# Weight sums in tiles 1 and 2 instead of 2 and 3, and seven block products from tile 3 on

## The chip, the cores and the metric

The kernel runs on all 8 cores of one Trainium2 chip. Each core handles one stream of 8192 frames and one short "sample" stream of 16 frames; the cores exchange nothing. The metric is the device time of the slowest core in microseconds (us). A core has five engines with a program each: TensorE (PE in the rows; PEld is its weight load), VectorE (DVE), ScalarE (ACT), GpSimd (POOL) and SyncE (SP, which here only issues transfers). They meet through semaphores. POOL issues transfers too, on a queue of its own.

## What is computed

One layer of a streaming encoder, for 8192 frames of 1024 channels:

```python
z = x @ w_in + b_in                       # 1024 -> 512 (u) + 512 (a) + 512 (g)
v = a * sigmoid(g)
mix = concat(pool_mixer(u),               # trailing means over 2/4/8/16 frames, per-group map
             silu(layer_norm(conv31(v)))) # causal depthwise convolution, 31 taps
h = layer_norm(ALPHA * x + mix @ w_out + b_out)
y = layer_norm(ALPHA * h + relu(h @ w_up)**2 @ w_down)   # 1024 -> 4096 -> 1024
```

## The kernel before

**Tiles and blocks.** A core works through 16 tiles of 512 frames, numbered 0 to 15; tile 1 is the second one. The weights are 21 blocks of 1024x512, each 1 MB as bfloat16: b0 to b2 are w_in, b3 and b4 w_out, b5 to b12 w_up, b13 to b20 w_down. In tile i TensorE runs, in this order: the input projection of tile i+1 with b0, the output projection of tile i with b3 and b4, the rest of the input projection of tile i+1, the transposes of h, the up projection (b5 to b12, line 492) and the down projection (b13 to b20, line 510, `pe_down`). One block is 32 matmuls of 128x512.

**The ring.** A block passes through a ring of five buffers (`sb_wring`). `ring_order` lists the blocks in the order of use; a transfer into a buffer waits until the block before it in that buffer has been used (`wait_free`). SP reloads blocks from a scratch tensor `wscr` (`sp_reload`, line 1959).

**Where the scratch copy comes from.** The inputs are float32. The first time a block is used, POOL issues a transfer that casts it from `wblk` into the ring (`pool_cast`, line 1600), and SP stores the ring buffer to `wscr` (`sp_scratch`, line 1947) after waiting for that cast. Seven blocks, `LATE = (8, 10, 12, 14, 16, 18, 20)`, are cast a second time in tile 1 and stored only then. So in tile 1 the blocks b8, b10, ... b20 come by casts that stand in POOL's program, and the others by reloads on SP. In SP's program the store of b20 of tile 1 stands ahead of the first five reloads of tile 2 (b0, b3, b4, b1, b2).

**Weight sums.** From tile `W0` to tile 14 the down projection is done with seven products of half-size blocks in place of eight (`pe_product`, line 553): 7 products x 2 blocks x 2 row groups x 8 matmuls = 224 matmuls, against 2 x 4 blocks x 4 row groups x 8 = 256. The seven products need eight more blocks in `wscr` (21 to 28), which are sums of blocks of w_down. `WSUM` says in which tile which set is made: in its keys' tiles SP loads eight halves of blocks (0.5 MB each, `sp_wsum_in`, line 1979, with the homes M0, R0, R1, M1 for one half and H0, L, H1, P for the other), POOL subtracts them (`pool_wsum`, line 1790, 128x2048, four operations for each half) and stores the results (`pool_wsum_out`, line 1798). The homes are buffers that are otherwise in use at other times of the tile (`sb_tmp`, `sb_acc`, `sb_mix`, `sb_hT`, `sb_lnb`, `sb_ptmp`), so in the tile and the one behind it the instructions that use these buffers wait for the stores: the squares of the convolution, the last taps of two of its channel groups, the mean square, silu and the writes of hT.

**Order.** The order of each engine's work is written out by hand, the two queues' too. On POOL, tile i runs: normalisation of y of tile i-1, the windows of tile i+1, then

```python
for c in range(4):
    if i in WSUM and c == 2:
        pool_wsum(i, 0)
    pool_h(i, c)                        # lines 1744, 1748, 1751
    if i == 1 and c % 2 == 0:
        pool_late(14 + c)               # casts of b14 and b16
if i == 1:
    pool_late(18)
if i in WSUM:
    pool_wsum(i, 1)
if nx:
    for c in range(4):
        pool_x1(nx, c)                  # line 1724
...
if i == 1:
    pool_late(20)
```

On SP, the half H1 is loaded behind the store of the block that comes two places before b18, that is b16.

Of the kernel before, what the change touches and what calls it, by code (L numbers as in the profile page):

```python
# [99 lines left out]

SEQ7 = (13, 14, 15, 16, 23, 24, 25, 26, 21, 22, 27, 28, 19, 20)
NSCR = 29
W0 = 4

WSUM = {2: 0, 3: 1}


def seven(t, n_ptiles):
    return t != "s" and W0 <= t < n_ptiles - 1

# [15 lines left out]
def emit(n_ptiles, known):  # L126
# [30 lines left out]
    with stack:  # L157
# [639 lines left out]
        def act_prep(t, c):  # L797
            T = TW(t)
            if c == 0:
                if not smp(t) and t - 1 in WSUM:  # L800
                    act.wait_ge(s_ts["M0"], t - 1)
                    act.wait_ge(s_ts["M1"], t - 1)
                act.wait_ge(s_v, tmp_of[n_glu[0] - 1])
                if n_prep:
                    act.wait_ge(s_qb, (n_prep[-1], 2))
                n_prep.append(t)
            act.wait_ge(*conv_of(t, c))
            act.e.activation(out=tmps[c][:, 0:T], in_=A(t)[:, c, 0:T], func=AF.Square).then_inc(s_cq.h, s_cq.tick((t, c)))  # L808
# [39 lines left out]
        def act_mean_sq(t):  # L848
# [3 lines left out]
            else:  # L852
                act.wait_ge(s_lnA, ln_before(t))
            if not smp(t) and t - 1 in WSUM:
                act.wait_ge(s_ts["L"], t - 1)
# [13 lines left out]
        def act_silu(t, c):  # L869
# [3 lines left out]
            if before(t) is not None and wino(t - 1):  # L873
                act.wait_ge(s_dn, (t - 1, "w", 7, 1))
            if not smp(t) and t - 1 in WSUM:
                act.wait_ge(s_ts["R1"], t - 1)
# [18 lines left out]
        def act_hT(t, p):  # L895
            T = TW(t)
            if not smp(t) and t - 1 in WSUM:
                act.wait_ge(s_ts["H0"], t - 1)
# [51 lines left out]
        def act_ynorm(t, c):  # L950
            n, s = ROWS(t), stat2[SC(t, c)]
            act.wait_ge(s_m2, (t, c))
            x = xrow(t, c)
            act.e.activation(out=x[0:n, :], in_=x[0:n, :], func=AF.Identity, bias=s[0:n, 16:17],  # L954
                             scale=s[0:n, 15:16]).then_inc(s_xn.h, s_xn.tick((t, c)))
# [7 lines left out]
        def act_program():  # L963
# [43 lines left out]
            for i in tiles:  # L1007
# [31 lines left out]
                for mc in range(32):  # L1039
# [4 lines left out]
                    if POST(i) and mc in POST_ACT:  # L1044
                        act_ynorm(i - 1, POST_ACT[mc])
                    if mc == (31 if i in WSUM else 26):
                        act_prep(nx, 0)
# [56 lines left out]
        def dve_taps(t):  # L1104

            for pair in ((0, 1), (2, 3)):
                for k in range(KC):
                    for c in pair:
# [16 lines left out]
                        else:  # L1125
                            dve.wait_ge(s_tap, (t, c, k - 1))
                            dve.wait_ge(s_mixc, (t - 1, c))
                            if c > 1 and wino(t - 1):
                                dve.wait_ge(s_dn, (t - 1, "w", 7, 1))
                            if c > 1 and t - 1 in WSUM:  # L1130
                                dve.wait_ge(s_ts["R0"], t - 1)
# [1037 lines left out]
```

## Time and profile before

| what | value |
|---|---|
| median of 3 timed runs | 2468.32 us |
| lowest and highest of them | 2441.48 and 2891.42 us |
| profiled execution, its time | 2422.71 us |
| its span (slowest core, core 2) | 2421.7 us |
| spans of the 8 cores | 2412.4 to 2421.7 us |
| TensorE, busy share of the span | 97% |
| VectorE, GpSimd, ScalarE | 84%, 67%, 47% |

The span runs from the first to the last instruction of a core; 1.0 us lies around it. All rows below are of core 2 of the profiled execution, and their times count from the start of its span. A tile is counted from the first matmul that uses its b0: tile 1 begins at 276.93, tile 2 at 437.57, tile 3 at 584.83, tile 4 at 732.09 us.

### The profile page before, as it was taken

How to read it: one execution, taken by the hardware profiler on the slowest of the kernel's cores; microseconds unless marked ns; L12 is line 12 of the kernel's file. 1: busy time of each engine (PE TensorE's matmuls, PEld its weight loads, DVE VectorE, ACT ScalarE, POOL GpSimd, SP SyncE). 2: the span in 40 equal slices, each digit the busy share in tenths (PEclk: the TensorE clock that was granted, in tenths of full speed). 3: DMA queues.
4: the chain of work that ended last, by engine and by line, in shares of the span. 5: the costliest groups of instructions: out<-in, count | busy, mean ns of one | idle time of the engine just before them, and what ended most of it. 6: DMA issues, size and time to landing. Idle time of an engine off the chain costs nothing.

```text
span 2421.7 us, 40637 instructions; the slowest of 8 cores (2412.4 to 2421.7 us)
## 1 busy us (share of the span) xinstructions
PE 2359.1 (97%) x11566; PEld 1102.1 (46%) x11788; DVE 2024.9 (84%) x3399; ACT 1149.0 (47%) x1764; POOL 1633.5 (67%) x1144
## 2 busy tenths in 40 slices
PE   8899998999999999999999999999999999999898
PEld 3345443444444444444444444444444444444363
DVE  5877787797978979899898989989898998989803
ACT  2553361553626446263644626354462736456370
POOL 5755174497796949586794958678594867859460
PEclk9999999999999999999999999999999999999999
DMA  9779599696886766777666677766667777666653
GB/s 184 183 151 205 164 218 245 191 301 202 252 276 193 245 241 220 270 237 256 224 239 234 225 262 235 267 214 247 230 229 255 238 268 224 237 225 218 217 183 106
DMA packets 93194, 545.66 MB, mean 225 GB/s; under 512 B 12433, under 2 KB 14737, under 8 KB 37681
## 3 DMA queue, kind: packets, MB, share of 16 engines
q1 hardware_dynamic: 73442, 458.02, 55.3%
q0 software_dynamic: 19536, 85.04, 16.4%
q8 instruction: 101, 1.65, 0.3%
q14 instruction: 115, 0.94, 0.1%
HBM read 523.93 MB, written 64.21 MB: 243 GB/s over the span
## 4 chain that ended last, share of the span: by engine, by line
PE 92%; DMA 3%; issue 2%; POOL 1%; DVE 1%; ACT 1%; DVEq 0%; ACTq 0%; POOLq 0%; SPq 0%
PE bank L492 35%; PE bank L553 21%; PE bank L361 13%; PE bank L510 9%; PE bank L455 8%; DMA sb_wring<-wblk 1%; PE bank L470 1%; PE bank L592 1%; DMA sb_wring<-wscr 1%; PE bank L400 1%; PE bank L575 1%; POOL sb_acc L1673 0%; PE bank L388 0%; PE bank L610 0%; DVE sb_xrt L1263 0%
## 5 line engine op out<-in xcount | busy, mean ns | idle before, releaser
L1123 DVE SCALAR_TENSOR_TENSOR bank<-sb_vext,sb_params,bank 128x512 f32<-128x512 f32 x1740 | 1153.8, 750 | 0.0
L492 PE MATMUL bank<-sb_hT,sb_wring 128*128 128x512 bf16 x3818 | 842.0, 379 | 6.0 <-DMA sb_wring<-wblk 1.3
L492 PEld LDWEIGHTS bank<-sb_hT,sb_wring 128*128 128x128 bf16 x3904 | 381.9, 98 | 462.0 <-issue 4.0
L553 PE MATMUL bank<-sb_wring,sb_rb 128*128 128x512 bf16 x2072 | 457.8, 379 | 2.1
L923 ACT ACTIVATE sb_rtmp<-bank 128x512 f32<-128x512 f32 (+1 forms) x525 | 307.2, 585 | 201.5 <-PE bank L492 197.8
L933 ACT ACTIVATE sb_rb<-sb_rtmp 128x512 bf16<-128x512 f32 (+1 forms) x524 | 324.9, 620 | 49.0 <-ACT sb_rtmp L923 1.1
L361 PE MATMUL bank<-sb_xT,sb_wring 128*128 128x512 bf16 x1408 | 322.0, 382 | 1.7
L553 PEld LDWEIGHTS bank<-sb_wring,sb_rb 128*128 128x128 bf16 x2112 | 206.7, 98 | 249.2
L510 PE MATMUL bank<-sb_wring,sb_rb 128*128 128x512 bf16 x1096 | 245.0, 382 | 7.3 <-DMA sb_wring<-wscr 5.5
L455 PE MATMUL bank<-sb_wring,sb_mix 128*128 128x512 bf16 x1000 | 225.6, 382 | 1.9 <-ACT sb_mix L878 0.3
L808 ACT ACTIVATE sb_tmp<-sb_acc 128x512 f32<-128x512 f32 x64 | 38.2, 622 | 381.4 <-DVE sb_acc L1132 340.2
L361 PEld LDWEIGHTS bank<-sb_xT,sb_wring 128*128 128x128 bf16 x1440 | 139.8, 98 | 161.6 <-issue 4.7
L1804 POOL TENSOR_TENSOR sb_xrt<-sb_xrt,sb_hT 128x512 f32<-128x512 f32 x22 | 28.0, 1273 | 257.9 <-DVE sb_hT L1380 257.9
L1724 POOL TENSOR_TENSOR sb_xrt<-sb_xrt,sb_row 128x1024 f32<-128x1024 f32 x64 | 154.0, 2438 | 46.5 <-DMA sb_xrt<-xp 46.4
L510 PEld LDWEIGHTS bank<-sb_wring,sb_rb 128*128 128x128 bf16 x1120 | 109.7, 98 | 139.1 <-issue 10.5
L1757 POOL TENSOR_TENSOR sb_xrt<-sb_xrt,sb_row 128x1024 f32<-128x1024 f32 x60 | 142.1, 2369 | 26.6 <-ACT sb_xrt L954 26.2
L1748 POOL TENSOR_TENSOR sb_xrt<-sb_xrt,sb_row 128x1024 f32<-128x1024 f32 x64 | 151.2, 2362 | 9.6 <-POOL sb_xrt L1744 0.2
L1751 POOL TENSOR_TENSOR sb_xrt<-sb_xrt,sb_row 128x1024 f32<-128x1024 f32 x64 | 151.1, 2361 | 9.5 <-POOL sb_xrt L1748 0.6
L455 PEld LDWEIGHTS bank<-sb_wring,sb_mix 128*128 128x128 bf16 x1024 | 100.7, 99 | 123.4 <-issue 5.3
L1736 POOL TENSOR_TENSOR sb_stat<-sb_stat,sb_mhalf 128x1 f32<-128x1 f32 (+1 forms) x65 | 37.3, 579 | 177.1 <-DVE sb_stat L1403 176.9
L1759 POOL TENSOR_TENSOR sb_xrt<-sb_xrt,sb_row 128x1024 f32<-128x1024 f32 x60 | 145.4, 2423 | 8.6
L947 ACT ACTIVATE sb_rb<-sb_xrt,sb_stat 128x1024 bf16<-128x1024 f32 x60 | 74.2, 1238 | 143.9 <-DVE sb_stat L1282 143.9
(198 smaller groups left out, 2656.8 us busy)
## 6 DMA issues: line engine op xcount, KB each, us to landing
sb_wring<-wscr SPq DMA_DIRECT2D x371, 1024.0 KB, 6.6
sb_xrt<-xp SPq DMA_DIRECT2D x64, 512.0 KB, 9.8
yp<-sb_xrt POOLq DMA_DIRECT2D x60, 512.0 KB, 4.7
sb_wring<-wblk POOLq DMA_DIRECT2D x21, 1024.0 KB, 17.1
wscr<-sb_wring SPq DMA_DIRECT2D x18, 1024.0 KB, 13.3
sb_xT<-xpt POOLq DMA_DIRECT2D x15, 1024.0 KB, 14.0
sb_xrt<-wblk POOLq DMA_DIRECT2D x4, 1024.0 KB, 14.6
wscr<-sb_xrt SPq DMA_DIRECT2D x3, 1024.0 KB, 8.4
```

The costliest lines, as they stand in the source:

```text
L361: mm = pe.e.matmul(o[:, 0:T], w[:, k, j * 128:(j + 1) * 128], x[:, k, 0:T], start=k == 0, stop=k == 7)
L455: mm = pe.e.matmul(o[0:n, :], MIX(t)[:, k, c * 128:c * 128 + n], w[:, k, :], start=k == 0, stop=k == 7)
L492: mm = pe.e.matmul(out, w[:, k, i * 128:(i + 1) * 128], HT(t)[:, k, 0:T], start=k == 0, stop=k == 7)
L510: mm = pe.e.matmul(o[0:n, :], rb[:, m, c * 128:(c + 1) * 128], w[:, k, :], start=qd == 0 and k == 0, stop=qd == 3 and k == 7)
L553: mm = pe.e.matmul(o[:], a, w[:, k, :], start=frees is not None and q + k == 0, stop=q == 1 and k == 7, skip_group_check=frees is None)
L923: act.e.activation(out=r[:, 0:n], in_=BK.of[("up",) + key][:, 0:n], func=AF.Relu).then_inc(s_relu.h, s_relu.tick(key))
L933: act.e.activation(out=out, in_=r[:, 0:n], func=AF.Square).then_inc(s_rb.h, s_rb.tick(rt_of[k]))
L1123: dve.e.scalar_tensor_tensor(out=o[:], in0=src, scalar=wk, in1=o[:], op0=ALU.mult, op1=ALU.add).then_inc(s_tap.h, s_tap.tick((t, c, k)))
L1724: pool.e.tensor_tensor(out=x[0:n, :], in0=x[0:n, :], in1=rows[4][0:n, :], op=ALU.add).then_inc(s_x1.h, s_x1.tick((t, c)))
L1748: pool.e.tensor_tensor(out=x[0:n, :], in0=x[0:n, :], in1=rows[0][0:n, :], op=ALU.mult).then_inc(s_h.h, s_h.tick((t, c, 1)))
L1751: pool.e.tensor_tensor(out=x[0:n, :], in0=x[0:n, :], in1=rows[1][0:n, :], op=ALU.add).then_inc(s_h.h, s_h.tick((t, c)))
L1759: pool.e.tensor_tensor(out=x[0:n, :], in0=x[0:n, :], in1=rows[3][0:n, :], op=ALU.add).then_inc(s_y.h, s_y.tick((t, c)))
```

## The change

Two tables of numbers change: the first tile with seven products goes from 4 to 3, and the tiles in which the two sets of sums are made go from 2 and 3 to 1 and 2.

```diff
-W0 = 4
-
-WSUM = {2: 0, 3: 1}
+W0 = 3
+
+WSUM = {1: 0, 2: 1}
```

Tile 3 gets the program that tile 4 had, tiles 4 to 14 keep theirs (tile 4 gets that of tile 5), and tile 3 makes no sums. Tile 1, which has the seven casts of the late blocks, now makes sums as well. TensorE's program differs in tile 3 alone, where 256 matmuls of line 510 become 224 of line 553. The other engines' programs differ in tiles 1 to 4; it shows at three places.

The first place is on POOL in tile 1, from the second `pool_h` to the cast of b16 (`sb_wring4<-wblk`). Before:

```order
L1751 TENSOR_TENSOR sb_xrt<-sb_xrt,sb_row1 128x1024
L1744 TENSOR_SCALAR sb_xrt<-sb_xrt,sb_stat12 128x1024
L1748 TENSOR_TENSOR sb_xrt<-sb_xrt,sb_row0 128x1024
L1751 TENSOR_TENSOR sb_xrt<-sb_xrt,sb_row1 128x1024
L1600 DMA sb_wring4<-wblk 128x4096
```

After:

```order
L1790 TENSOR_TENSOR sb_tmp<-sb_acc,sb_tmp 128x2048
L1790 TENSOR_TENSOR sb_acc<-sb_mix,sb_acc 128x2048
L1798 DMA wscr<-sb_tmp 128x2048
L1790 TENSOR_TENSOR sb_mix<-sb_mix,sb_tmp 128x2048
L1798 DMA wscr<-sb_acc 128x2048
L1790 TENSOR_TENSOR sb_tmp<-sb_tmp,sb_mix 128x2048
L1798 DMA wscr<-sb_mix 128x2048
L1798 DMA wscr<-sb_tmp 128x2048
L1744 TENSOR_SCALAR sb_xrt<-sb_xrt,sb_stat12 128x1024
L1748 TENSOR_TENSOR sb_xrt<-sb_xrt,sb_row0 128x1024
L1751 TENSOR_TENSOR sb_xrt<-sb_xrt,sb_row1 128x1024
L1600 DMA sb_wring4<-wblk 128x4096
```

The first half of the sums, four operations and four stores, now stands between the second and the third `pool_h`, ahead of the cast of b16.

The second place is further on in POOL's tile 1, from the cast of b18 (`sb_wring0`) to that of b20 (`sb_wring3`). Before it read as follows; the rows of line 1724 are the sums of the next tile's input with its bias:

```order
L1600 DMA sb_wring4<-wblk 128x4096
L1744 TENSOR_SCALAR sb_xrt<-sb_xrt,sb_stat13 128x1024
L1748 TENSOR_TENSOR sb_xrt<-sb_xrt,sb_row0 128x1024
L1751 TENSOR_TENSOR sb_xrt<-sb_xrt,sb_row1 128x1024
L1600 DMA sb_wring0<-wblk 128x4096
L1724 TENSOR_TENSOR sb_xrt<-sb_xrt,sb_row4 128x1024 x4
L1600 DMA sb_wring3<-wblk 128x4096
```

After, from the cast of b18 on:

```order
L1600 DMA sb_wring0<-wblk 128x4096
L1790 TENSOR_TENSOR sb_hT<-sb_lnb,sb_hT 128x2048
L1790 TENSOR_TENSOR sb_lnb<-sb_hT,sb_lnb 128x2048
L1798 DMA wscr<-sb_hT 128x2048
L1790 TENSOR_TENSOR sb_hT<-sb_hT 128x2048
L1798 DMA wscr<-sb_lnb 128x2048
L1790 TENSOR_TENSOR sb_ptmp<-sb_ptmp,sb_hT 128x2x1024
L1798 DMA wscr<-sb_hT 128x2048
L1798 DMA wscr<-sb_ptmp 128x2x1024
L1724 TENSOR_TENSOR sb_xrt<-sb_xrt,sb_row4 128x1024 x4
L1600 DMA sb_wring3<-wblk 128x4096
```

The second half of the sums now stands between the cast of b18 and the four rows of line 1724, and with both halves ahead of it the cast of b20 is the last of POOL's tile 1.

The third place is on SP in tile 1, from the store of b14 (`wscr<-sb_wring1`) to the first reload of tile 2 (b0 in `sb_wring4`). Before:

```order
L1947 DMA wscr<-sb_wring1 128x4096
L1959 DMA sb_wring2<-wscr 128x4096
L1947 DMA wscr<-sb_wring4 128x4096
L1959 DMA sb_wring1<-wscr 128x4096
L1947 DMA wscr<-sb_wring0 128x4096
L1947 DMA wscr<-sb_wring3 128x4096
L1959 DMA sb_wring4<-wscr 128x4096
```

After:

```order
L1947 DMA wscr<-sb_wring1 128x4096
L1979 DMA sb_ptmp<-wscr 128x2x1024
L1959 DMA sb_wring2<-wscr 128x4096
L1979 DMA sb_hT<-wscr 128x2048
L1947 DMA wscr<-sb_wring4 128x4096
L1979 DMA sb_hT<-wscr 128x2048
L1959 DMA sb_wring1<-wscr 128x4096
L1947 DMA wscr<-sb_wring0 128x4096
L1947 DMA wscr<-sb_wring3 128x4096
L1959 DMA sb_wring4<-wscr 128x4096
```

Three of the eight half loads (P, H0, H1) now stand in this stretch; the second `sb_hT` row, H1, comes directly behind the store of b16 (`wscr<-sb_wring4`), which waits for the cast of b16. The other five stand earlier in tile 1.

## Rows read from the trace of the kernel before

**Rows 1.** TensorE's waits over the whole span: waiter, releaser, us in total, times, longest.

```profile
PE bank L510 <- DMA sb_wring<-wscr: 5.5, 1, 5.5
PE bank L492 <- DMA sb_wring<-wblk: 1.3, 1, 1.3
```

**Rows 2.** Stretches of tiles 1 to 4: busy us of PE, PEld, DVE, ACT, POOL; clock; DMA.

```profile
276.93:437.57 160.64, 151.54 (x707) 69.58 (x721) 123.19 (x207) 70.11 (x105) 86.81 (x65) 0.98 0.85 217
437.57:584.83 147.26, 146.52 (x693) 67.73 (x706) 121.89 (x200) 67.87 (x102) 116.39 (x70) 1.00 0.78 243
584.83:732.09 147.26, 146.52 (x694) 67.72 (x707) 123.87 (x204) 69.32 (x105) 116.84 (x71) 1.00 0.79 243
732.09:872.44 140.35, 139.66 (x663) 64.61 (x674) 127.47 (x215) 71.71 (x108) 96.23 (x65) 1.00 0.71 237
```

**Rows 3.** TensorE in tile 1, in order of time: start, us, line, count [idle before].

```profile
352.19 20.88 PE L492 MATMUL bank<-sb_hT,sb_wring 128*128 128x512 bf16 x94 [1.26 <-DMA sb_wring<-wblk]
...
380.41 20.88 PE L510 MATMUL bank<-sb_wring,sb_rb 128*128 128x512 bf16 x94 [0.43 <-DMA sb_wring<-wblk]
406.77 20.17 PE L510 MATMUL bank<-sb_wring,sb_rb 128*128 128x512 bf16 x78 [5.48 <-DMA sb_wring<-wscr]
...
437.57 7.07 PE L361 MATMUL bank<-sb_xT,sb_wring 128*128 128x512 bf16 x32
```

**Rows 4.** Two stretches of tile 1, with the granted clock behind POOL's column.

```profile
400.00:410.00 10.00, 4.52 (x14) 1.56 (x13) 9.79 (x16) 0.00 (x0) 0.00 (x0) 0.78 1.01 196
410.00:420.00 10.00, 9.95 (x41) 4.31 (x41) 6.66 (x11) 1.44 (x3) 0.00 (x0) 0.88 1.04 307
```

**Rows 5.** POOL in tile 1, in order of time: third pool_h, three casts, line 1724.

```profile
371.32 1.20 POOL L1744 TENSOR_SCALAR sb_xrt<-sb_xrt,sb_stat 128x1024 f32<-128x1024 f32 x1
...
377.47 0.60 POOL L1600 DMA_DIRECT2D sb_wring<-wblk  x1
...
384.26 0.60 POOL L1600 DMA_DIRECT2D sb_wring<-wblk  x1
384.89 9.26 POOL L1724 TENSOR_TENSOR sb_xrt<-sb_xrt,sb_row 128x1024 f32<-128x1024 f32 x4
394.92 0.57 POOL L1600 DMA_DIRECT2D sb_wring<-wblk  x1 [0.77 <-PE bank L510]
```

**Rows 6.** The casts of line 1600 from 300 to 440 us, issue to landing.

```profile
DMA to landing us min/median/max: 12.7/16.0/21.8
```

**Rows 7.** POOL in tile 2, which has sums before the change, in order of time.

```profile
520.42 4.07 POOL L1790 TENSOR_TENSOR sb_tmp<-sb_acc,sb_tmp 128x2048 bf16<-128x2048 bf16 x1
...
538.90 1.20 POOL L1744 TENSOR_SCALAR sb_xrt<-sb_xrt,sb_stat 128x1024 f32<-128x1024 f32 x1
...
545.07 1.20 POOL L1744 TENSOR_SCALAR sb_xrt<-sb_xrt,sb_stat 128x1024 f32<-128x1024 f32 x1
...
555.25 4.07 POOL L1790 TENSOR_TENSOR sb_lnb<-sb_hT,sb_lnb 128x2048 bf16<-128x2048 bf16 x1
...
569.67 11.81 POOL L1724 TENSOR_TENSOR sb_xrt<-sb_xrt,sb_row 128x1024 f32<-128x1024 f32 x4
```

**Rows 8.** Half-block loads of tile 2: H0 and H1 (median); all eight, to landing.

```profile
sb_hT<-wscr SPq DMA_DIRECT2D x2, 512.0 KB, 12.4
...
DMA to landing us min/median/max: 10.3/17.3/23.4
```

**Rows 9.** SP in tile 1: reload of b11; stores of b16, b18, b20; reloads behind.

```profile
330.35 0.32 SPq L1959 DMA_DIRECT2D sb_wring<-wscr  x1
...
392.01 0.32 SPq L1947 DMA_DIRECT2D wscr<-sb_wring  x1
...
401.90 10.89 SPq L1947 DMA_DIRECT2D wscr<-sb_wring  x2
413.47 60.98 SPq L1959 DMA_DIRECT2D sb_wring<-wscr  x10
```

**Rows 10.** The first reload of tile 2, issued at 413.47: KB, us to landing.

```profile
sb_wring<-wscr SPq DMA_DIRECT2D x1, 1024.0 KB, 13.8
```

## The prediction

> **What bounds the kernel now.** I read the table of busy shares first: TensorE is busy for 97% of the span, so the question is where it waits. The view of its waits [rows 1] answers that: over the whole span no wait for a weight transfer is longer than 5.5 us, and the stretches [rows 2] show in which tile it is. Tiles 2 and 3 last 147.26 us each to the hundredth, with sums made in both, and tile 4, the first with seven products, 140.35. These tiles are TensorE's own pace: VectorE is the next, at 122 to 127 us. Tile 1 is the odd one: 160.64 us with the busiest transfers (share 0.85 over the tile, 1.01 and 1.04 in the two stretches of [rows 4]). In its order of time [rows 3] TensorE stops three times for a block: 1.26 us for b10, 0.43 for b14 (both casts), 5.48 for the reload of b17. So in tile 1, and only there, the end is set by transfers, and the change puts eight loads, eight operations and eight stores into it.
>
> A second thing is to be seen behind the 5.48 us: the granted clock is 0.78 and 0.88 in the next two stretches [rows 4], a mix of full and half clock (2.4 and 1.2 GHz). From 406.77 to 437.57 TensorE works without a wait [rows 3] on four blocks and the two matmuls of the statistics, 130 matmuls; at 6.91 / 32 = 0.216 us each ([rows 2], below) they need 28.1 us and took 30.8. So 2.7 us are lost to the clock behind such a wait.
>
> **What the change removes.** Tile 3 gets tile 4's program: 32 matmuls fewer. Tile 3 now takes 147.26 and tile 4 140.35 [rows 2], so the gain is 6.91 us. VectorE is no bound in such a tile (127.47 of 140.35). It drops the sums from tile 3, which cost TensorE nothing there (tiles 2 and 3 at 147.26 with them, though the transfers had shares of 0.78 and 0.79). Nothing else becomes shorter by itself.
>
> **What it adds on POOL in tile 1.** POOL waits for nothing before its second pool_h ends at 371.32 [rows 5]; its windows and pool_h hang on ScalarE and VectorE, not on the late blocks, so I keep that time. The last load that the first half needs, M1, stands right behind the reload of b11, which goes out at 330.35 [rows 9]; the longest half load of tile 2 took 23.4 [rows 8], so it is there by 355. Then:
>
> First half of the sums: from 520.42 to 538.90 in tile 2 [rows 7], that is 18.5 us. It ends at 389.8.
> Third pool_h: 371.32 to 377.47, 6.15 us [rows 5]; the cast of b16 goes out at 396.0, not at 377.47. The cast of b18 goes out 6.8 us later, at 402.7, not at 384.26.
>
> The casts of tile 1 land 12.7 to 21.8 us after issue, median 16.0 [rows 6]. The one of b16 has the four stores of sums (2 MB) ahead of it in POOL's queue, so I take 17: b16 lands at 413. TensorE is ready for it at 380.41 + 2 x 6.9 = 394.2 (b14 and b15, one block being 32 x 0.216 us; [rows 3]). No work covers this wait, since everything of the down projection is in order: it stands for some 19 us and loses 2.7 to the clock. The wait for b17 and its clock (5.48 + 2.7) go away in exchange, as b17's reload has landed by 413. From there b16 to b19 and the two matmuls of the statistics: 4 x 6.9 + 0.4 + 2.7 = 30.8, as now from b17 to b20, to 443.8.
>
> VectorE is behind the same wait: its sums of y's first half need b16, the remaining taps stand behind them, and the statistics, in the middle of b19, behind these. Today TensorE finds them ready [rows 3]. It will come to them 5.5 us sooner after b16 than now (8.2 us at b17 are gone, 2.7 come), so they may be late by that much; b20's wait (below) covers it.
>
> **What it adds on SP.** SP's program waits for the cast of b16 before it stores it (392.01 [rows 9]), and the load of H1 is queued behind that store: it goes out at 413. H0 and H1 took 12.4 us in tile 2 [rows 8], so H1 lands at 425. POOL has done the first operation of the second half by then (402.7 + 0.6 + 4.1) and waits. From the second operation to the end of the half POOL takes 569.67 - 555.25 = 14.4 us [rows 7]: 439.8. The four rows of line 1724 take 9.26 in tile 1 [rows 5] and 11.81 in tile 2 [rows 7]; I take the nearer, tile 1's: 449.1. Only now the cast of b20 goes out, not at 394.92: 54 us later. By then the other transfers of the tile are nearly done, and I take 14 us, near the low end of [rows 6]: 463. Ready since 443.8, TensorE waits 19 us, runs b20 in 6.9 and loses 2.7 again: 472.6.
>
> The shortest cast of this tile took 12.7 us [rows 6]. The Trainium skill, DMA: Bandwidth & Descriptors, section "Anatomy of one DMA — SWDGE (gpsimd) path", gives for a transfer that POOL issues about 2.0 us and the bytes over 436 GB/s, which for the 2 MB of float32 that a cast reads is 6.8 us by estimate; the sum would come to 2445 us. The row is nearly twice that, so I go by the row.
>
> Behind SP's store of b20 stand the five reloads of tile 2. The first follows about 1 us behind the store of b20, as 413.47 does now (401.90 + 10.89 is its end; [rows 9]), so at 464; it took 13.8 us among full queues [rows 10] and needs less among empty ones: I take 10, 474, for a TensorE that is ready at 472.6. So tile 2 begins at 474 instead of 437.57 [rows 3]: 36.4 us late. Its output projection needs b3 and b4 6.9 us later, and these are next in the same queue; I count nothing for them, and 5 us at the upper end.
>
> **Edits that I cost at nothing.** ScalarE's squares and mean square, the last taps of VectorE and silu wait for the stores of sums in tile 1. The first half's stores go out by 391, and the last taps cannot run before b16, at 413. The mean square waits for a store that goes out near 433 (425 + 2 x 4.1), and the statistics come near 440; what follows from it is wanted by the output projection at 481, so even a store as slow as the slowest half load, 23.4 [rows 8], is covered by b20's wait. Without that cover it would cost up to 433 + 23.4 - 440 = 16 us. The writes of hT in tile 2 come about 28 us into it, long after the second half's stores. Tiles 2 and up have the queues that tiles 3 and up had.
>
> **The sum.** +36.4 in tile 1, -6.91 in tile 3, nothing in between can take back a delay of TensorE, as it waits for nothing there: +29.5. The profiled execution took 2422.71 (its span 2421.7 and 1.0 around it): 2452 us.
>
> Bounds, by the nearest rows. Three landings follow one another on the path (b16, H1, b20; 17 + 12 + 14 = 43 us in my sum), with 14.4 and line 1724 in between. Low: 12.7, 10.3 and 12.7 [rows 6, 8], 36 in all, 7 us less: 2445. High: 21.8, 23.4 and 21.8, 11.81 for line 1724, and the 5 us for tile 2's blocks: 24 + 2.5 + 5 more, and the first reload hidden (-1.4): 2482. A gain is excluded by these rows unless the first cast is not late at all.
>
> **How that stands to the timed runs.** The three timed runs lie 19, 46 and 469 us above the profiled execution. The lowest would put the changed kernel at 2471, the median at 2498. A measurement of this kernel can hardly tell less than 2%, 49 us, from no change; the forecast is +1.2%.
>
> **Rivals.**
>
> *The sums hide in tile 1 as they do in tiles 2 and 3.* For it: there the same loads and stores, at a share of 0.78, cost TensorE nothing [rows 2]. Then the 6.91 is gained, 2416, and the 8.2 at b17 may go too, if its reload meets other traffic: 2408. Against it: in tiles 2 and 3 no block hangs on POOL. Here the cast of b16 would have to be issued before the sums; at 396.0 its issue alone is later than TensorE's need at 394.2. 0.05.
>
> *Transfers decide more than the order.* Tile 1's transfers are full before 8 MB are added, 1.01 and 1.04 where I could see [rows 4]. The tile had 0.85 of 160 us. At tile 2's cost for sums, bounded by its whole share (0.78 x 147 = 115 against 0.71 x 140 = 100, though tile 4 reloads 6 MB more for its products), 8 MB are 15 to 30 us. If they are added to the chain instead of filling its gaps, each of the three landings goes to its longest row: the upper sum, 2482, and with one more wait like b17's (8.2) 2490. It decides where the three landings together take 20 us more than my 43, since 49 us are 2%. Against it: the chain leaves 19 + 19 us of TensorE's waits for the transfers to drain. 0.13, and this is the case with slower by over 2%.
>
> *The change doesn't do what it says:* tile 3 with seven products right behind a tile with sums takes 147 rather than 140, for a product's block that comes too late. Then 2459. Tile 4 was in the same place behind tile 3 and ran at its pace [rows 2]. 0.04.
>
> **How the numbers follow.** My forecast, 2445 to 2472, has 0.78 and is the likeliest at 2452; the rivals have 0.05, 0.13 and 0.04. The range runs from 2434, leaving out the faster rival, to 2492, over both forms of the second rival and over the level of the lowest timed run (2471). Faster by over 2%: 0.01; within 2%: 0.86; slower by over 2%: 0.13.
>
> **What would show it.** In the profile after: tile 1 near 197 us and tile 3 at 140.35; in TensorE's waits two of 15 to 25 us for a cast (line 510, `sb_wring<-wblk`) and none for b17; POOL waiting between the first and the second operation of the second half for a transfer into `sb_hT`; the cast of b20 issued near 449; the first reload of tile 2 directly behind it landing, at 463. I am wrong if the cast of b16 lands before 400, if the two waits are under 10 us, or if a wait shows up in tiles 2 to 14.

## The result, and the profile after

The changed kernel took 2482.66 us (median of 4 runs, 2477.77 to 2498.13), the kernel before 2454.90 in the same comparison: a ratio of 1.0215, interval 1.0135 to 1.0295. In each of its runs one or two pairs of cores had a lower granted clock, in the profile 0.81 from 173 to 333 us, which begins before the two programs differ; the comparison was therefore made again (below) and gave 1.0144, interval 1.0122 to 1.0167, or +35 us. The forecast was +29.5, or 1.2%.

The view of the cores shows the pair, here cores 4 and 5, against the other six, which ended at 2441.5 to 2450.7 us (2412.4 to 2421.7 for eight cores before):

```profile
core 1: 2450.7 us, clock 0.986
...
core 4: 2476.7 us, clock 0.974
core 5: 2472.2 us, clock 0.974
```

Everything below is core 1, one of the six. Its stretches of tiles 1, 2 and 3 (columns as in [rows 2]):

```profile
275.20:473.75 198.55, 158.82 (x730) 70.64 (x727) 143.79 (x212) 70.46 (x105) 123.76 (x82) 0.91 0.78 204
473.75:621.01 147.26, 147.25 (x706) 67.72 (x707) 119.95 (x195) 69.24 (x103) 116.16 (x69) 1.00 0.86 261
621.01:761.36 140.35, 140.35 (x675) 64.61 (x674) 128.01 (x215) 70.44 (x106) 96.37 (x65) 1.00 0.70 235
```

Tiles 2 and 3 are what was forecast (tile 2 takes 147.3 us on three of the six cores, 148.8 to 148.9 on the others), so the time is in tile 1. Tile 1 lasts 192.7 to 198.5 us on the six cores, and lasted 152.8 to 161.4 on the eight before. TensorE in it, in order of time, as in [rows 3]:

```profile
368.22 16.39 PE L492 MATMUL bank<-sb_hT,sb_wring 128*128 128x512 bf16 x64 [10.28 <-DMA sb_wring<-wscr]
391.72 30.68 PE L510 MATMUL bank<-sb_wring,sb_rb 128*128 128x512 bf16 x128 [7.10 <-DMA sb_wring<-wscr]
423.17 17.43 PE L510 MATMUL bank<-sb_wring,sb_rb 128*128 128x512 bf16 x80 [0.77 <-DMA sb_wring<-wscr]
455.58 0.59 PE L434 MATMUL bank<-sb_lnb,sb_ones_bf 128*128 128x512 bf16 x1 [14.99 <-DVE sb_lnb L1217]
...
464.73 8.75 PE L510 MATMUL bank<-sb_wring,sb_rb 128*128 128x512 bf16 x32 [3.60 <-DMA sb_wring<-wblk]
473.75 7.07 PE L361 MATMUL bank<-sb_xT,sb_wring 128*128 128x512 bf16 x32 [0.27 <-issue]
```

The two long waits for casts are not there. In their place stand three others: 10.28 us for the reload of b11, 7.10 for that of b13, and 14.99 for VectorE's sums ahead of the statistics. (On three of the six cores b16 is waited for too, 3.68 to 9.86 us.) Yet tile 2 begins at 473.75, where the forecast had 474. POOL's rows (as [rows 5] and [rows 7]) show why:

```profile
369.69 4.06 POOL L1790 TENSOR_TENSOR sb_tmp<-sb_acc,sb_tmp 128x2048 bf16<-128x2048 bf16 x1
...
394.26 0.61 POOL L1600 DMA_DIRECT2D sb_wring<-wblk  x1
...
425.74 4.06 POOL L1790 TENSOR_TENSOR sb_hT<-sb_lnb,sb_hT 128x2048 bf16<-128x2048 bf16 x1 [23.16 <-DMA sb_hT<-wscr]
431.29 4.07 POOL L1790 TENSOR_TENSOR sb_lnb<-sb_hT,sb_lnb 128x2048 bf16<-128x2048 bf16 x1 [1.49 <-DMA sb_hT<-wscr]
...
435.89 4.07 POOL L1790 TENSOR_TENSOR sb_hT<-sb_hT 128x2048 bf16<-128x2048 bf16 x1
...
440.50 3.84 POOL L1790 TENSOR_TENSOR sb_ptmp<-sb_ptmp,sb_hT 128x2048 bf16<-128x2048 bf16 x1
...
445.66 9.22 POOL L1724 TENSOR_TENSOR sb_xrt<-sb_xrt,sb_row 128x1024 f32<-128x1024 f32 x4
454.83 0.56 POOL L1600 DMA_DIRECT2D sb_wring<-wblk  x1
```

The cast of b16 is issued at 394.26 (forecast 396.0) and that of b20 at 454.83 (449.1); it landed 9.8 us later, at 464.6 (463). The first reload of tile 2 went out at 465.1 and landed at 473.4.

These rows also show that POOL's long wait, 23.16 us, is for H0, ahead of the first operation of the second half; H1, ahead of the second, cost 1.49. SP issued H0 at 402.81 only. It stands there behind the reload of b17, and this reload has to wait until b12, which was in the same buffer, has been stored. The store of b12, issued at 366.59, and the load of H0 took, from issue to landing:

```profile
wscr<-sb_wring SPq DMA_DIRECT2D x1, 1024.0 KB, 35.8
sb_hT<-wscr SPq DMA_DIRECT2D x1, 512.0 KB, 22.7
```

Before, on core 2, the store of b12 took 15.8.

**The reloads.** The reload of b11, issued at 328.89, and that of b13, issued at 352.39, each behind half loads, took:

```profile
DMA to landing us min/median/max: 39.1/39.1/39.1
...
DMA to landing us min/median/max: 39.0/39.0/39.0
```

Before, on core 2, they took:

```profile
DMA to landing us min/median/max: 23.6/23.6/23.6
...
DMA to landing us min/median/max: 17.8/17.8/17.8
```

The seven casts, on POOL's queue, hardly changed (16.0 in the median of [rows 6]):

```profile
DMA to landing us min/median/max: 9.8/17.6/21.9
```

So it is what shares SP's queue that is late. The Trainium skill, DMA: Bandwidth & Descriptors, section "Queues, rings and completion order", says that each DMA engine goes round between the queues that have work for it; by that rule a backlog costs its own queue most, and the trace agrees.

**VectorE.** Its six additions ahead of the statistics (lines 1217 and 1224) took 0.68 us each before, as in the first and last of the six on core 2:

```profile
412.96 0.69 DVE L1217 TENSOR_TENSOR sb_lnb<-sb_acc 128x512 f32<-128x512 f32 x1
...
415.97 0.68 DVE L1224 TENSOR_TENSOR sb_lnb<-sb_tmp 128x512 bf16<-128x512 f32 x1
```

After, on core 1:

```profile
434.07 1.83 DVE L1217 TENSOR_TENSOR sb_lnb<-sb_acc 128x512 f32<-128x512 f32 x1
435.83 4.70 DVE L1224 TENSOR_TENSOR sb_tmp<-sb_tmp 128x512 f32<-128x512 f32 x1
440.45 4.45 DVE L1217 TENSOR_TENSOR sb_lnb<-sb_lnb,sb_acc 128x512 f32<-128x512 f32 x1
444.82 0.68 DVE L1224 TENSOR_TENSOR sb_tmp<-sb_tmp 128x512 f32<-128x512 f32 x1
445.42 10.02 DVE L1217 TENSOR_TENSOR sb_lnb<-sb_lnb,sb_acc 128x512 bf16<-128x512 f32 x1
455.36 0.68 DVE L1224 TENSOR_TENSOR sb_lnb<-sb_tmp 128x512 bf16<-128x512 f32 x1
```

Laid beside POOL's rows, the additions of 4.70 and 4.45 us run beside one operation of line 1790 each (435.89 and 440.50), and that of 10.02 beside the streak of four of line 1724 (445.66 to 454.88). The six last 22.0 us in place of 3.7.

### The profile page after: what moved, and what is told of

Read it like the earlier page. It is cut to its first block, busy times and chain, and to the rows that moved or that the text cites. A ratio compares the mean times of both kernels' runs of the same rounds, so it can differ in the third digit from the quotient of the medians.

```text
span 2476.7 us, 40659 instructions; the slowest of 8 cores (2441.5 to 2476.7 us)
## 1 busy us (share of the span) xinstructions
PE 2383.8 (96%) x11535; PEld 1106.1 (45%) x11756; DVE 2050.4 (83%) x3411; ACT 1150.0 (46%) x1766; POOL 1654.6 (67%) x1156
## 4 chain that ended last, share of the span: by engine, by line
PE 87%; DMA 5%; POOL 3%; issue 2%; DVE 2%; ACT 1%; DVEq 0%; POOLq 0%; ACTq 0%; SPq 0%
PE bank L492 33%; PE bank L553 23%; PE bank L361 13%; PE bank L455 8%; PE bank L510 6%; DMA sb_wring<-wblk 2%; DMA sb_hT<-wscr 1%; DMA wscr<-sb_wring 1%; PE bank L470 1%; PE bank L592 1%; PE bank L400 1%; PE bank L575 1%; POOL sb_acc L1673 0%; POOL sb_xrt L1724 0%; DVE sb_xrt L1263 0%
## 5 line engine op out<-in xcount | busy, mean ns | idle before, releaser
L1333 DVE TENSOR_TENSOR sb_xrt<-bank,sb_xrt 128x512 f32<-128x512 f32 x32 | 22.0, 688 | 156.7 <-PE bank L510 145.0
## 6 DMA issues: line engine op xcount, KB each, us to landing
sb_xT<-xpt POOLq DMA_DIRECT2D x15, 1024.0 KB, 14.7
```

## The experiments

Two theories stood at first. *Order*: the sums ahead of the casts on POOL, and H1 behind b16's store, set the end. *Transfers*: 8 MB more on full queues set it, whatever the order. VectorE's long additions made a third. The first four kernels ran on a chip where the kernel before took 2533.87 us and TensorE's clock dipped in later tiles as well, so their waits and tile 1 are compared among themselves. The diffs are against the changed kernel unless the text names another; `...` marks lines left out.

**The sums alone,** without the earlier seven products:

```diff
-W0 = 3
+W0 = 4
```

> One part of the change alone: the sums in tiles 1 and 2, but seven products from tile 4 on as before. All theories: tile 1 as in the changed kernel (193 to 199 us on undisturbed cores), tile 3 back at 147.26 us, spans 6.9 us longer than the changed kernel's 2441 to 2451. If the seven products of tile 3 cost something elsewhere, the spans are less than 6.9 us longer.

Tile 1 took 193.5 to 201.5 us (median 195.9). The loss belongs to the sums; the products of tile 3 have no part in it. Tile 3 was not back at 147.26 but at 149.3 to 150.3, on this chip with its dips of the clock. On core 0 VectorE's six additions took 0.69 us each, and there the two forecast waits, for b16 and b20, did stand, at 10.5 and 17.1:

```profile
412.25 26.66 PE L510 MATMUL bank<-sb_wring,sb_rb 128*128 128x512 bf16 x112 [10.48 <-DMA sb_wring<-wblk]
459.93 9.44 PE L510 MATMUL bank<-sb_wring,sb_rb 128*128 128x512 bf16 x32 [17.14 <-DMA sb_wring<-wblk]
```

**The casts first:** b16's ahead of the first half, b18's and b20's ahead of the second.

```diff
                     if i in WSUM and c == 2:
+                        if i == 1:
+                            pool_late(16)
                         pool_wsum(i, 0)
...
                     pool_late(18)
+                    pool_late(20)
                 if i in WSUM:
                     pool_wsum(i, 1)
...
-                if i == 1:
-                    pool_late(20)
```

> The changed kernel with the three casts moved ahead of the sums on POOL in tile 1: b16 ahead of the first half, b18 and b20 ahead of the second. Nothing is left out. Theory A (order: the casts queued behind the sums on POOL, and what SP queues behind them, set the end of tile 1): b20 no longer waits, tile 1 falls from about 197 us on the undisturbed cores to 165 to 172, and the spans from about 2449 to 2417 to 2424. Theory B (volume: 8 MB more in full queues, in whatever order): the waits for the reloads of b11 and b13 (10 and 7 us) stay and new ones come behind them, tile 1 stays over 188. Theory C (VectorE's sums for the statistics are held up while POOL works through its own two-input operations, 11 to 15 us of TensorE's wait): that wait stays and now counts, tile 1 near 180.

The wait for b20 went on every core, yet tile 1 still took 183.0 to 197.0 us (median 192.2, against 195.9 in the run above). On four cores the statistics, 16.4 to 17.8 us late, stood in its place; core 0:

```profile
456.38 0.58 PE L434 MATMUL bank<-sb_lnb,sb_ones_bf 128*128 128x512 bf16 x1 [17.75 <-DVE sb_lnb L1217]
```

On core 5, where five of the six additions took 0.7 us, that wait was absent, and tile 1 took 183.0. On cores 6 and 7 a reload, b17's, was waited for 9.7 and 9.3 us instead. So the order alone does not set the end.

**VectorE's running sums in PSUM.** All but the first two additions then read one operand from a bank of PSUM.

```diff
             a, q = csum[:, 0:T], tmps[0][:, 0:T]
+            q0 = q
+            if t == 2:
+                a, q = C[0][:], C[1][:]
...
-            dve.e.tensor_tensor(out=q if c < 3 else qbuf[:, 0:T], in0=q, in1=tmps[c][:, 0:T],
+            dve.e.tensor_tensor(out=q if c < 3 else qbuf[:, 0:T], in0=q0 if c == 1 else q, in1=tmps[c][:, 0:T],
```

> The changed kernel with VectorE's running sums ahead of the statistics of tile 2 kept in PSUM, so that four of its six operations have one input from SBUF and one from PSUM, not two from SBUF. Theory C: VectorE's six operations take under 12 us in place of 21, and TensorE's wait for the statistics falls from 11 to 15 us to under 6. Theory A: tile 1 hardly changes all the same (193 to 199 us), since the cast of b20 is what ends last; the wait moves to b20. If the statistics set the end, tile 1 falls by 6 to 9 us. If VectorE's slowness there is not from the two SBUF inputs, its operations stay at 21 us.

The statistics' wait fell to 0 to 5.5 us, and the one for b20 rose to 9.5 to 17.6: tile 1 at 194.5 to 201.6, unchanged. Core 4:

```profile
440.75 0.58 PE L434 MATMUL bank<-sb_lnb,sb_ones_bf 128*128 128x512 bf16 x1 [3.72 <-DVE sb_lnb L1222]
457.11 10.02 PE L510 MATMUL bank<-sb_wring,sb_rb 128*128 128x512 bf16 x31 [9.62 <-DMA sb_wring<-wblk]
```

With the casts first the statistics come last, and with the statistics early the cast does. Each hides the other; neither edit by itself moved the median of tile 1 by more than 4 us.

**No loads in tile 1:**

```diff
+                if t == 1:
...
+                    x = y = one
...
         def sp_wsum_in(t, k):
...
+            if t == 1:
+                return
```

> The changed kernel with the eight half loads of tile 1 left out; POOL's eight operations of tile 1 take constants in place of the blocks (so the first set of sums holds zeros), at the same places and with the same stores. Theory A: the waits for H0 and H1 on POOL go (25 us), the cast of b20 goes out near 431 and not near 455, tile 1 falls by about 20 to 177; b16 is waited for by 12 us or more, since it is cast as late as before and TensorE comes sooner. Theory B: the waits for b11 and b13 fall under 3 us each, and tile 1 falls by those 17 us and no more. Both can hold; told apart by whether the wait for b16 takes the place of those for b11 and b13.

This kernel stores wrong sums, so it is of use for its times alone. The waits for b11 and b13 vanished, and tile 1 took 168.7 to 171.5 us on six cores (177.2 and 179.2 on two that began it late). Core 3's waits in the down projection and behind it:

```profile
403.71 26.02 PE L510 MATMUL bank<-sb_wring,sb_rb 128*128 128x512 bf16 x112 [4.93 <-DMA sb_wring<-wblk]
434.73 7.07 PE L510 MATMUL bank<-sb_wring,sb_rb 128*128 128x512 bf16 x32 [1.11 <-DMA sb_wring<-wblk]
```

The wait for b16 was 3.4 to 8.5 us, not the 12 or more expected. The cast of b20 went out at 425.7 on core 3, and VectorE's sums were in time, 0.7 us late on one core. So the loads are worth some 25 us in the median, 195.9 against 171.0, with the order left as it is (some of it is POOL's operations, which took 3.6 us each on constants in place of 4.07): by the queue ahead of b11 and b13, and by POOL's wait for H0 and H1, which makes b20 late and brings POOL's later operations beside VectorE's additions.

The next four ran together, on a chip where the kernel before took 2431.12 us.

**The early half loads behind the reloads,** POOL's order as in the change:

```diff
         WSUM_AT = {4: ("M0", "R0"), 5: ("R1",), 6: ("M1",), 8: ("L",), 11: ("P",), 12: ("H0",), 13: ("H1",)}
+        WSUM_AT1 = {6: ("M0", "R0", "R1"), 8: ("M1", "L"), 11: ("P",), 12: ("H0",), 13: ("H1",)}
...
-                        for home_of in WSUM_AT.get(k, ()):
+                        for home_of in (WSUM_AT1 if i == 1 else WSUM_AT).get(k, ()):
```

> The five early half loads of tile 1 moved behind reloads on SP's queue (M0, R0, R1 behind b11's, M1 and L behind b13's), the order of POOL unchanged. Theory (POOL's order sets the end, and the waits for b11 and b13 are hidden before it): those two waits fall from 17 us together to under 6, but b16's cast is issued as before near 394 us or later, the waits for b16, the statistics or b20 grow by as much, and tile 1 stays at 192 to 202 us. Rival (the queue set the end): tile 1 shorter by the two waits, 176 to 184.

b11's wait went and b13's stayed at 4.7 to 9.7, more than expected. Tile 1: 190.9 to 201.2 us (median 193.4), near what the theory of order had; the wait for b16 grew to 5.4 to 14.3. POOL still waited 15.5 to 23.1 us for H0. Core 1:

```profile
412.19 26.53 PE L511 MATMUL bank<-sb_wring,sb_rb 128*128 128x512 bf16 x112 [10.93 <-DMA sb_wring<-wblk]
449.69 0.58 PE L435 MATMUL bank<-sb_lnb,sb_ones_bf 128*128 128x512 bf16 x1 [10.97 <-DVE sb_lnb L1218]
```

On core 4 VectorE added before POOL (six times 0.68 us), and TensorE then waited for b20 itself:

```profile
467.95 9.42 PE L511 MATMUL bank<-sb_wring,sb_rb 128*128 128x512 bf16 x31 [21.51 <-DMA sb_wring<-wblk]
```

**Casts first and sums in PSUM** (the diffs above, both):

> The cast of b16 ahead of the first half, those of b18 and b20 ahead of the second half, and VectorE's running sums of tile 1's second group in PSUM, both in one kernel. Theory (two paths side by side, POOL's order and VectorE's sums, each hiding behind the other, with the waits for b11 and b13 ahead of both): the waits for b20's cast and for the statistics both fall under 5 us, those for the reloads of b11 and b13 stay at some 17 us together, and tile 1 lasts 176 to 186 us instead of 193 to 202. Rival 1 (the transfers set the end whatever the order): another reload comes late by as much, and tile 1 stays above 190. Rival 2 (only POOL's order counted): tile 1 as with the casts alone ahead, 191 to 197 on most cores.

Neither b20 nor the statistics held TensorE longer than 3.4 us, and tile 1 fell to 177.6 to 188.1 us on six cores; 191.7 and 194.6 on cores 6 and 7, which waited 7.5 and 10.5 for the reload of b17 as well, as rival 1 has it. But tile 2 rose from 147 to 150 to 164. Core 4 of this kernel, at the two early reloads and in tile 2:

```profile
366.24 15.63 PE L492 MATMUL bank<-sb_hT,sb_wring 128*128 128x512 bf16 x62 [9.24 <-DMA sb_wring<-wscr]
392.71 43.67 PE L510 MATMUL bank<-sb_wring,sb_rb 128*128 128x512 bf16 x189 [10.84 <-DMA sb_wring<-wscr]
...
464.01 5.87 PE L361 MATMUL bank<-sb_xT,sb_wring 128*128 128x512 bf16 x16 [7.69 <-DVE sb_xrt L1338]
```

**All three edits:**

> All three: casts ahead of the sums, VectorE's sums in PSUM, and the five early half loads behind the reloads. Theory (three causes, each hiding the others): waits for b11 and b13 under 6 us together, statistics and b20 under 5, tile 1 165 to 175 us, within 10 of the kernel before; with tile 3 shorter by 6.91 the kernel is within 3 us of the one before plus what is left, 0 to 8 us slower. Rival (8 MB more cost transfer time wherever they stand): other blocks are late by some 15 us, tile 1 at 180 or more.

Tile 1 was 179.8 to 182.6 us on every core, the rival's figure: b13 was waited for 13.9 to 17.4, and on seven cores b19 for 1.2 to 6.5 more. Tile 2 took 153 to 169. The ratio was 1.0087, interval 1.0058 to 1.0116, the lowest ratio taken here, and still slower than the kernel before. What is late in tile 2 is told by ScalarE on core 0, in its step behind the statistics (line 857 of the change):

```profile
461.47 0.60 ACT L858 ACTIVATE sb_lnb<-bank 128x512 f32<-128x512 f32 x1 [30.02 <-DMA wscr<-sb_lnb]
```

It waits for the store of the second half's L, whose buffer it overwrites. VectorE waits behind it, and the second half of y behind that.

**Casts first and sums in PSUM, without the loads** (the three diffs):

> As the kernel with casts first and sums in PSUM, but without the eight half loads of tile 1: POOL subtracts a constant from itself in their place, so the sums that are stored are wrong and only the work on POOL and the eight stores remain. Theory: what the loads cost is the waits for b11, b13 and what follows them, so tile 1 is at 156 to 164 us, the kernel before's, and the sums' operations and stores cost nothing once the casts stand ahead. Rival (stores and POOL's operations cost transfer or port time by themselves): 167 to 172, as without loads in the order of the change.

Tile 1: 164.4 to 181.1 us, median 168.8, nearer the rival; the waits are for b18, 1.5 to 12.9 on seven cores, and on three for b13, 7.8 to 14.7. Tile 2 was back at 147.3 on six cores. Against a median of 185.3 with the loads, these cost 16.5 us in tile 1 and the late store in tile 2. Against 156.2 before, stores and operations cost another 13; what makes b13 and b18 late without the loads is not settled. The kernel without loads in the order of the change had a median of 171.0, on another chip: without the loads, the other two edits are worth about 2 us.

**The change again, and two more repairs,** with a kernel before at 2424.43 us:

> The changed kernel once more, with more rounds and on one chip with the three that follow it in this study. The sum of the prediction gives +29.5 us on a core whose clock is not held down, that is a ratio of 1.012 (1.010 to 1.017), tile 1 at 191 to 199 us and tile 3 at 140.35. Rival (the change costs the 2.2% of the first comparison by itself): 1.020 to 1.025, with tile 1 as before and the rest of the time somewhere in tiles 2 to 15.

Ratio 1.0144; tile 1 took 190.6 to 203.3 us (median 199.1, at the upper end of what was expected) and tile 3 140.35, as the sum has it, not the rival. Core 3, where VectorE added before POOL, has the wait that was forecast:

```profile
468.90 8.70 PE L510 MATMUL bank<-sb_wring,sb_rb 128*128 128x512 bf16 x32 [22.05 <-DMA sb_wring<-wblk]
```

Next, against the kernel with all three edits, line 1724's rows ahead of the second half and PSUM in the next tile as well:

```diff
+                if i == 1:
+                    for c in range(4):
+                        pool_x1(nx, c)
                 if i in WSUM:
                     pool_wsum(i, 1)
...
-            if t == 2:
+            if t in (2, 3):
```

> The kernel with all three edits, and two more for what came late in tile 2: the four sums of the next input with its bias stand ahead of the second half, where POOL waits for a load anyway, and VectorE's sums go to PSUM in the next tile too. Theory (each repair uncovers what stood next in the same two queues): tile 1 stays near 181 us, its b13 wait at 14 to 17; in tile 2 the waits for line 1338's operand and for the statistics go, and tile 2 falls from 153 to 169 us to 147 to 150; span 2425 to 2434 us. Rival (the late transfers of tile 1 are simply carried on): tile 2 stays above 153 with other waits.

The theory failed: tile 2 took 166.7 to 170.0 us on every core, and the ratio was 1.0137 (1.0114 to 1.0160). The wait for the operand stayed (7.99 us on core 1), so POOL's late rows were not its cause. The trace of core 1 shows the chain to the store of L: POOL issued it at 446.55, behind the operations that had waited for H0 and H1; it took 13.0 us; ScalarE went on at 459.68, and VectorE came to the operand that TensorE waits for at 466.48. No kernel here moved that store by itself. And VectorE met POOL's streak, this time in tile 2. VectorE on core 1, the second addition still with two operands from SBUF:

```profile
598.47 0.70 DVE L1223 TENSOR_TENSOR bank<-sb_acc 128x512 f32<-128x512 f32 x1
599.08 9.93 DVE L1230 TENSOR_TENSOR bank<-sb_tmp 128x512 f32<-128x512 f32 x1
608.92 0.69 DVE L1223 TENSOR_TENSOR bank<-bank,sb_acc 128x512 f32<-128x512 f32 x1
```

and POOL there:

```profile
599.21 9.23 POOL L1730 TENSOR_TENSOR sb_xrt<-sb_xrt,sb_row 128x1024 f32<-128x1024 f32 x4
```

Against this last kernel, with nothing of the sums ahead of b13's reload:

```diff
-        WSUM_AT1 = {6: ("M0", "R0", "R1"), 8: ("M1", "L"), 11: ("P",), 12: ("H0",), 13: ("H1",)}
+        WSUM_AT1 = {8: ("M0", "R0", "R1", "M1", "L"), 11: ("P",), 12: ("H0",), 13: ("H1",)}
```

> The same, with all five early half loads behind the reload of b13, so that nothing of the sums stands ahead of b11 or b13. Theory (8 MB more cost transfer time wherever they stand once the queues are full): b13's wait falls under 5 us, but b15's, b17's or b19's reload, which the loads now delay, comes late by 8 us or more, and tile 1 stays at 176 to 184. Rival (it is only the place in the queue): no reload is late by more than 5 us, tile 1 at 163 to 170 us, and the kernel within 3 us of the kernel before.

b13's wait fell to 0 to 2.7 us, and b15's, which had been short, was 13.9 to 21.1. Tile 1: 178.2 to 190.5; ratio 1.0191 (1.0133 to 1.0248). Core 2:

```profile
408.41 16.04 PE L511 MATMUL bank<-sb_wring,sb_rb 128*128 128x512 bf16 x64 [21.08 <-DMA sb_wring<-wscr]
```

The loads delay whichever reload follows them. Another queue for them was not tried.

**No addition with two operands from SBUF,** a test of VectorE's hold alone, against the kernel with the inputs ahead:

```diff
+            if c == 1 and t in (2, 3):
...
+                dve.e.tensor_scalar(out=a, in0=A(t)[:, 0, 0:T], scalar1=1.0, scalar2=None, op0=ALU.mult).then_inc(s_cb.h, s_cb.tick((t, "a")))
...
+                dve.e.tensor_scalar(out=q, in0=q0, scalar1=1.0, scalar2=None, op0=ALU.mult).then_inc(s_qb.h, s_qb.tick((t, "a")))
...
```

> The kernel before this one but one (casts and inputs ahead, loads late, sums in PSUM in both tiles), with VectorE copying the first terms of its sums to PSUM too, so that none of its additions in the two tiles with sums reads two operands from SBUF. Theory (VectorE is held only while it reads two operands from SBUF beside POOL): all its additions there take 0.67 to 0.80 us on every core, none 4 or 10; the wait of 7.4 us for the statistics at the end of tile 2 goes, tile 2 falls from 167 to 157 to 161 us on every core; the wait of 4 to 8 us for line 1339's operand stays, since it hangs on a store; span 2440 to 2450 us, ratio 1.007 to 1.012. Rival (POOL's streak of four holds any instruction of VectorE): additions of 4 to 10 us still show, and tile 2 stays at 167.

All 128 instructions of the sums (eight on eight cores in two tiles) took 0.68 or 0.69 us, and tile 2 fell to 156.0 to 160.5 on every core. The ratio was 1.0114 (1.0094 to 1.0134). VectorE on core 1, amid POOL's streak:

```profile
590.87 0.69 DVE L1232 TENSOR_TENSOR bank<-bank,sb_acc 128x512 f32<-128x512 f32 x1
591.47 0.69 DVE L1241 TENSOR_TENSOR bank<-bank,sb_tmp 128x512 f32<-128x512 f32 x1
```

```profile
590.75 9.31 POOL L1741 TENSOR_TENSOR sb_xrt<-sb_xrt,sb_row 128x1024 f32<-128x1024 f32 x4
```

## Why the prediction was right or wrong

**Tile 3 and tile 2: right.** -6.91 us, and 147.26 for a tile 2 in front of it. The rivals "the sums hide" and "the change doesn't do what it says" fell with the first profile.

**The chain of POOL and SP: its times right, one of its waits not.** b16 landed at 413.0 (forecast 413), b20 at 464.6 (463). The landings of b16, H1 and b20 took 18.7, 17.7 and 9.8 us, 46 against my 43. But "POOL has done the first operation of the second half by then" did not hold: that operation began at 425.74, when H0 had come, not at 403. POOL waiting between the first and the second operation, which I gave as a sign, is seen on one of the 16 cores of the two profiles of the change (core 4 of the repeat, 18.03 us); on the others the wait is for H0, 18 to 26 us, and H1 adds 0 to 2.1. On core 1 the path by H0 and its operation ends at 429.8 and that by H1 at 431.1, so the end came out as forecast although I had only one of the two. That is luck, and so is that tile 2 begins within 1 us of the forecast on core 1: on the other undisturbed cores it begins at 462.9 to 472.3.

**What it adds on SP: the step that failed.** It counted H1 behind b16's store and gave no price to the five half loads that go out earlier on the same queue. They delay the reloads of b11 and b13, 10.28 and 7.10 us on core 1, and the stores there: b12's took 35.8 us in place of 15.8, and H0 stands behind it. "TensorE is ready for it at 394.2" therefore did not hold, and of the 19 us forecast at b16 0 to 10 were left. In the kernel with late loads the two waits fell from some 17 us to 5 to 10, and tile 1 to 193.4 in the median, against 195.9 to 199.1 on two other chips: while the order stands, most of what these waits take comes out of the wait for the chain's end.

**VectorE: a term of the wrong size.** "They may be late by that much", 5.5 us, was 11 to 15 on the six cores, since the working had the additions at their old duration. That b20's wait covers it held in the sum: the 15.0 and 3.6 us on core 1 stand where 19 were forecast, and where VectorE was not held (core 3 of the repeat) the wait for b20 is 22.05.

**Edits costed at nothing: right only under the cover named.** "Without that cover" a store of the second half was to cost up to 16 us; with b20's cast early it does hold up tile 2, by up to 9.7 us at TensorE in the last kernel.

**The sum.** +29.5 against +35. Most of the difference is the base: I took b17's wait of 8.2 us with its clock as removed, but before the change that wait, 5.48 us on core 2, was 0.86 on core 6 and absent on the others. Of the eight tiles 1 before, six took 152.8 to 157.0, and the row I started from was 160.64. The median goes from 156.2 to 199.1 in the repeat, 36.0 us with tile 3's gain, where the forecast went from 160.64 to 197: 4.4 us of the 6.5 between them are the start, 2.1 the end. The absolute 2452 rested on the profiled execution; the repeat has 2459.76. The 2482.66 of the first comparison has in it, besides, cores at a lower clock (2476.7 us on core 4 against 2450.7 on the slowest of the six), which was no term of the sum.

**By its own test it was wrong:** two waits of 15 to 25 us for casts were announced, and under 10 us was to refute them. They were 0 to 10 and 1.1 to 3.6 on the six cores. In the repeat single cores had one of them (16.64 for b16 on core 4, 22.05 for b20 on core 3); both, at 10 us or more, stood only on core 0 of the kernel with the sums alone, where VectorE was not held. The wait for b17, announced as gone, was up to 2.95 on the six cores. The end came out near because the times of the chain did; how TensorE spent the time until then did not. "Transfers decide more than the order" was half right. Its condition, three landings 20 us over my 43, did not come: they were 46. But going without the loads, with the order of the change, took 25 us from tile 1, and casts first with the sums in PSUM took 10.6 with the loads and about 2 without (medians of kernels on different chips). The loads are not a term beside the order: POOL waits for H0 and H1, and the order hands that wait on to b20.

## What to carry to other kernels

When work is put ahead of a queue's items, price every item behind it, not only the one the program waits on, and ask for each wait on the path what would end second. A single repair that gains nothing does not acquit its cause: here, with the loads in place, casts first and sums in PSUM had to come together before tile 1 moved, and another cause, a buffer held by a late store, then showed in the next tile. An operation moved to POOL also costs VectorE where the two meet in time.

## What the runs showed of the hardware

An addition of VectorE of 128x512 with both operands in SBUF, 0.68 us alone, took 4.70 us beside one POOL operation of 4.07, 4.45 beside one of 3.84, and 10.02 beside a streak of four without a gap (9.2 us). Where its result went made no difference: written to PSUM, it still took 9.93 (the kernel with the inputs ahead). With one operand in PSUM it took 0.69 beside the same streak. The Trainium skill, GPSIMD Engine Reference, section "1. Specifications", has the SBUF interfaces of the two engines as shared, with contention for VectorE instructions that have two SBUF inputs; the runs agree. It goes the other way too: where VectorE's six additions were under way as POOL's four rows began, these took 11.81 us [rows 7] in place of 9.26 [rows 5]. The prediction had both rows and took the nearer without asking why they differ. What decides which engine gives way is not settled here: the addition of 10.02 us is recorded as begun 0.24 us ahead of POOL's streak, and was held all the same.
